# SyncE instead of ScalarE waits for the stores of three stages, and the last places of two stages carry no expert rows

### What does this kernel compute?

```python
u, v, q, k, vv, qm, gates = in_proj(x, w_in, ...)             # project
g_out  = spatial_gate(u, v, w_s, b_s)                         # local
m_out  = mem_attend(qm, mk, mv)                               # local
sb_out = sb_prompt(q, k, vv, bias)                            # prompt attention (sb_sample for the sample)
z = (gates[:, :, 0] * (g_out @ w_br_g) + gates[:, :, 1] * (sb_out @ w_br_sb)
     + gates[:, :, 2] * (m_out @ w_br_m))                     # sum
x = layer_norm(ALPHA * x + z @ w_out)                         # mix
x = layer_norm(ALPHA * x + peer(x))                           # route, then the expert rows
# peer: for each token and each of 8 heads the 16 best of 16384 experts:
#   hid = u_tab[idx] . x;  y += softmax(top) * gelu(hid) * v_tab[idx]
```

### What does the change do?

In project, local and prompt attention ScalarE no longer waits for the last stores; the `Store` object is returned, and SyncE waits on it in the next stage: ahead of its loads in local and in prompt attention and in sample attention, and in sum between the load of the spatial gate's result and the loads of the attentions' results. The tiles that the stores read (`stage`, `oT`) are allocated first in their stage. The function that spreads the rows leaves the last 4 places of sum and the last 3 of mix empty and spreads the same number of rows over the others.

```diff
@@ -156,9 +156,12 @@
     def __init__(self, peer, shares, limit):
         self.peer, self.shares, self.limit = peer, shares, limit
 
+    QUIET = dict(sum=4, mix=3)
+
     def steps(self, stage, i, places):
-        n = self.shares[stage]
-        return (i + 1) * n // places - i * n // places
+
+        n, filled = self.shares[stage], places - self.QUIET.get(stage, 0)
+        return (i + 1) * n // filled - i * n // filled if i < filled else 0
 
     def scalar(self, act, stage, i, places):
 
@@ -208,9 +211,9 @@
     chunks = [(c, min(512, T - c)) for c in range(0, T, 512)]
     ph, xT, x_loaded = own.ph, own.xT, own.x_loaded
     with ph.ctx:
+        stage = [ph.sb(f"st{i}", [P, 512]) for i in range(4)]
         memT = ph.sb("memT", [P, KD, NMEM]) if g == 0 else None
         wbuf = [own.w0 or ph.sb("w0", [P, KD, UW]), ph.sb("w1", [P, KD, UW])]
-        stage = [ph.sb(f"st{i}", [P, 512]) for i in range(4)]
         bank = [ph.ps(f"b{i}", [P, 512]) for i in range(4)]
         mem_loaded = sem("mem_loaded")
         w_loaded = [own.w0_loaded, sem("w1_loaded")]
@@ -322,12 +325,13 @@
                 act.wait_ge(evacuated, 4 + j + 1)
                 stored.start(act, j % 4, dst, stage[j % 4][:, 0:n])
                 bg.scalar(act, "project", j + 1, len(jobs) + 1)
-            stored.wait_all(act)
 
         @block.vector
         def _(v):
             for j in range(len(jobs) + 1):
                 bg.vector(v, "project", j, len(jobs) + 1)
+
+        return stored
 
 
 class LocalAhead:
@@ -374,7 +378,7 @@
         sp.dma_start(self.mv[:], self.dr["mv"].rearrange("m p c -> p m c")).then_inc(self.const_loaded, 16)
 
 
-def local_branches(nc, block, sem, dr, bg, g, tile0, tiles, own, following):
+def local_branches(nc, block, sem, dr, bg, g, tile0, tiles, own, projected, following):
 
     ph, ident, ones, tril, ws, bs = own.ph, own.ident, own.ones, own.tril, own.ws, own.bs
     lng, lnb, mkT, mv = own.lng, own.lnb, own.mkT, own.mv
@@ -410,6 +414,7 @@
 
         @block.sync
         def _(sp):
+            projected.wait_all(sp)
             if g == 0:
                 own.load_memory(sp)
             following.load(sp)
@@ -553,7 +558,8 @@
                 t = tile0 + n
                 mstored.start(act, s, dr["mT"][:, :, t * P:(t + 1) * P].rearrange("b p n -> p b n"), mout[s][:])
                 bg.scalar(act, "local", 5 * n + 4, places)
-            mstored.wait_all(act)
+
+        return mstored
 
 
 class PromptAhead:
@@ -591,17 +597,17 @@
                      .rearrange("t p c -> p t c")).then_inc(self.head_loaded[s], 16)
 
 
-def attend_prompt(nc, block, sem, dr, bg, g, tile0, tiles, own, following):
+def attend_prompt(nc, block, sem, dr, bg, g, tile0, tiles, own, mixed, following):
 
     ph, ident, neg, bias, qh, kh, vh = own.ph, own.ident, own.neg, own.bias, own.qh, own.kh, own.vh
     const_loaded, head_loaded, HR = own.const_loaded, own.head_loaded, own.HR
     RING = 4
     with ph.ctx:
+        oT = [ph.sb(f"oT{i}", [P, tiles * P]) for i in range(2)]
         positive = [ph.sb(f"positive{i}", [P, 512]) for i in range(RING)]
         soft = [ph.sb(f"soft{i}", [P, 512]) for i in range(RING)]
         sums = [ph.sb(f"sums{i}", [P, 512]) for i in range(2)]
         aT = [ph.sb(f"aT{i}", [P, 512]) for i in range(2)]
-        oT = [ph.sb(f"oT{i}", [P, tiles * P]) for i in range(2)]
         z = [ph.ps(f"z{i}", [P, 512]) for i in range(RING)]
         aT_ps = [ph.ps(f"aTp{i}", [P, 512]) for i in range(2)]
         o_ps = [ph.ps(f"o{i}", [P, P]) for i in range(2)]
@@ -628,6 +634,7 @@
 
         @block.sync
         def _(sp):
+            mixed.wait_all(sp)
             for h in range(HR, HEADS):
 
                 sp.wait_ge(summed, last_piece[(h - HR + 1) * tiles - 1] + 1)
@@ -790,7 +797,8 @@
             copy(N - 1)
             for k in range(N - 2, N):
                 keep(k)
-            o_stored.wait_all(act)
+
+        return o_stored
 
 
 def layer_norm_steps(prefix):
@@ -851,7 +859,7 @@
                 .then_inc(self.w_loaded[u % 3], 16)
 
 
-def gated_sum(nc, block, sem, dr, bg, g, T, cols, chunks, zT, own, following):
+def gated_sum(nc, block, sem, dr, bg, g, T, cols, chunks, zT, own, attended, following):
 
     NC = len(chunks)
     ph, bgate, xT, wbuf = own.ph, own.bgate, own.xT, own.wbuf
@@ -879,6 +887,7 @@
             if not own.loaded_ahead:
                 own.load(sp)
             sp.dma_start(brT[:, 0:GG, :], dr["gT"][:, :, cols].rearrange("b p n -> p b n")).then_inc(branches_loaded, 16)
+            attended.wait_all(sp)
             sp.dma_start(brT[:, GG:GG + HEADS, :], dr["sbT"][:, :, cols].rearrange("b p n -> p b n")).then_inc(branches_loaded, 16)
             sp.dma_start(brT[:, GG + HEADS:, :], dr["mT"][:, :, cols].rearrange("b p n -> p b n")).then_inc(branches_loaded, 16)
             for u in range(2, 2 * len(pairs)):
@@ -1176,7 +1185,7 @@
                 bg.vector(v, "route", i, places)
 
 
-def attend_sample(nc, block, sem, dr, bg, side):
+def attend_sample(nc, block, sem, dr, bg, side, attended):
 
 
 
@@ -2239,23 +2249,23 @@
 
             local_own = LocalAhead(nc, next(sides), sem("local"), dr, g)
             gate.leave_vector(block)
-            project(nc, block, sem("project"), dr, bg, g, tile0, tiles, project_own, local_own)
+            projected = project(nc, block, sem("project"), dr, bg, g, tile0, tiles, project_own, local_own)
             gate.close(block, vector_left=True)
             prompt_own = PromptAhead(nc, next(sides), sem("prompt"), dr, g, tile0, prompt_tiles)
-            local_branches(nc, block, sem("local"), dr, bg, g, tile0, tiles, local_own, prompt_own)
+            mixed = local_branches(nc, block, sem("local"), dr, bg, g, tile0, tiles, local_own, projected, prompt_own)
             gate.close(block)
             if sampling:
-                attend_prompt(nc, block, sem("prompt"), dr, bg, g, tile0, prompt_tiles, prompt_own, None)
+                attended = attend_prompt(nc, block, sem("prompt"), dr, bg, g, tile0, prompt_tiles, prompt_own, mixed, None)
                 gate.close(block)
-                attend_sample(nc, block, sem("sample"), dr, bg, next(sides))
+                attend_sample(nc, block, sem("sample"), dr, bg, next(sides), attended)
                 gate.close(block)
                 whole, zT, sum_own = merged(next(sides))
             else:
                 whole, zT, sum_own = merged(next(sides))
-                attend_prompt(nc, block, sem("prompt"), dr, bg, g, tile0, prompt_tiles, prompt_own, sum_own)
+                attended = attend_prompt(nc, block, sem("prompt"), dr, bg, g, tile0, prompt_tiles, prompt_own, mixed, sum_own)
                 gate.close(block)
             mix_own = MixAhead(nc, next(sides), sem("merge"), dr, g, MIX_PARTS_AHEAD[g])
-            gated_sum(nc, block, sem("merge"), dr, bg, g, T, cols, chunks, zT, sum_own, mix_own)
+            gated_sum(nc, block, sem("merge"), dr, bg, g, T, cols, chunks, zT, sum_own, attended, mix_own)
             gate.close(block)
             route_own = RouteAhead(nc, next(sides), sem("merge"), dr, g)
             mix_and_norm(nc, block, sem("merge"), dr, bg, g, tile0, tiles, zT, mix_own, route_own)
```

### Where does the old version spend its time?

How to read it: one execution, slowest core, us unless ns; L and a number is a source line. 1 busy time by engine, 2 the same in 40 slices (tenths; PEclk the granted TensorE clock), 3 DMA queues, 4 the chain that set the end, 5 groups by cost and what they waited for, 6 DMA issues and landing times. The chain is left out here.

```text
span 4665.6 us, 38503 instructions
## 1 busy us (share of the span) xinstructions
PE 3341.9 (72%) x10704; PEld 1763.7 (38%) x10704; DVE 3076.5 (66%) x5905; ACT 1059.8 (23%) x2156; POOL 1362.7 (29%) x1280
## 2 busy tenths in 40 slices
PE   8779985557968895565454548966947778777876
PEld 7467642344535343343111113423423333333322
DVE  0121268996776878997565657888686766756754
ACT  1220111352211011465232222221111111111121
POOL 0000023332323233311111113433344444444442
PEclk9889997678989996676666669978979889999899
DMA  5345489788999999766999998999889999999988
GB/s 208 120 145 188 152 340 390 269 293 334 380 384 362 349 379 384 268 229 248 412 365 402 413 354 328 389 364 362 334 341 421 421 421 421 421 421 421 421 359 331
DMA packets 312718, 1579.70 MB, mean 339 GB/s; under 512 B 36728, under 2 KB 96300, under 8 KB 156015
## 3 DMA queue, kind: packets, MB, share of 16 engines
q0 software_dynamic: 158288, 1151.42, 61.9%
q1 hardware_dynamic: 123710, 377.41, 21.3%
q10 hardware_dynamic: 30560, 49.03, 2.8%
HBM read 1526.49 MB, written 50.99 MB: 338 GB/s over the span
## 5 line engine op out<-in xcount | busy, mean ns | idle before, releaser
L1722 POOL DMA_INDIRECT peer_row<-in_peer_uv,peer_staged x608 | 727.4, 1196 | 1910.7 <-DVE peer_y L1929 1822.6
L1913 DVE SCALAR_TENSOR_TENSOR peer_row<-peer_row,peer_x 128x1024 f32<-128x1024 f32 x608 | 741.4, 1219 | 216.9 <-DMA peer_row<-in_peer_uv,peer_staged 168.5
L1929 DVE SCALAR_TENSOR_TENSOR peer_y<-peer_row,peer_coef,peer_y 128x1024 f32<-128x1024 f32 x608 | 777.0, 1278 | 0.0
L2093 PE MATMUL tail_y<-peer_row,tail_diag 128*128 128x512 f32 x960 | 479.5, 658 | 199.3 <-ACT tail_diag L2106 199.3
L2093 PE MATMUL tail_y<-tail_row,tail_diag 128*128 128x512 f32 x960 | 466.1, 644 | 132.2 <-ACT tail_diag L2106 132.2
L903 PE MATMUL gs_gp<-gs_xT,gs_w 128*128 128x256 f32 (+2 forms) x1152 | 398.7, 501 | 47.2 <-ACT gs_gate L928 19.5
L279 PE MATMUL pr_b<-pr_xT,pr_w 128*128 128x256 f32 (+2 forms) x1152 | 384.5, 497 | 64.6 <-DMA pr_w<-in_w_in 40.3
L2093 PEld LDWEIGHTS tail_y<-peer_row,tail_diag 128*128 128x128 f32 x960 | 197.1, 211 | 481.0 <-issue 276.4
L2054 POOL DMA_INDIRECT peer_row<-in_peer_uv,tail_staged x240 | 270.9, 1129 | 331.9 <-PE tail_y L2093 265.3
L2054 POOL DMA_INDIRECT tail_row<-in_peer_uv,tail_staged x240 | 273.8, 1141 | 297.0 <-PE tail_y L2093 251.5
L2093 PEld LDWEIGHTS tail_y<-tail_row,tail_diag 128*128 128x128 f32 x960 | 193.9, 206 | 403.6 <-issue 231.1
(11 more groups left out here) (217 smaller groups left out, 4304.5 us busy)
## 6 DMA issues: line engine op xcount, KB each, us to landing
sa_kc<-in_cache_k SPq DMA_DIRECT2D x128, 512.0 KB, 13.4
sa_vc<-in_cache_v SPq DMA_DIRECT2D x128, 512.0 KB, 8.6
pr_w<-in_w_in SPq DMA_DIRECT2D x27, 2048.0 KB, 10.7
gs_w<-in_w_gate SPq DMA_DIRECT2D x36, 1024.0 KB, 9.2
rt_w<-in_w_q SPq DMA_DIRECT2D x24, 1024.0 KB, 8.9
gs_w<-in_w_br SPq DMA_DIRECT2D x24, 512.0 KB, 6.4
gs_w<-in_w_br SPq DMA_DIRECT2D x12, 1024.0 KB, 7.1
mx_w<-in_w_out SPq DMA_DIRECT2D x12, 1024.0 KB, 11.1
```

Of the source, the lines that this page charges most:

```text
L1722: pool.indirect_dma_start(out=self.row[b][:], out_offset=None, in_=dr["peer_uv"], in_offset=bass.IndirectOffsetOnAxis(ap=self.staged[slot] ...
L1913: v.scalar_tensor_tensor(out=self.row[b][:, 0:D], in0=self.row[b][:, 0:D], scalar=1.0, in1=self.x1[:], op0=ALU.mult, op1=ALU.mult, accum_o ...
L1929: v.scalar_tensor_tensor(out=self.y[:], in0=self.row[b][:, D:2 * D], scalar=self.coef[:, col:col + 1], in1=self.y[:], op0=ALU.mult, op1=AL ...
L2093: done = pe.matmul(part[:], diag[r % (2 * ROWS)][:], row[place(j, k)][:, D + hf * 512:D + (hf + 1) * 512], start=j == start and k == 0, st ...
```

### How fast was the old version?

| | |
|---|---|
| time, median of 3 runs | 4660.1 us (4658.03 to 4674.28) |
| span of the profiled execution | 4665.6 us |
| busy: TensorE / VectorE / ScalarE / GpSimd | 72% / 66% / 23% / 29% of the span |
| DMA | 1579.70 MB, mean 339 GB/s |
| mean granted TensorE clock | 0.840 |

### What did the forecast say?

The prediction had TensorE and VectorE sharing the pace where the change acts, with little slack for rows. From 4660 us it took 13 for stores and 8 for sum, giving 4639 us, range 4615 to 4664.

### Faster or slower?

Change in run time: +0.38%.

| | before | after |
|---|---|---|
| time, median of 10 runs each | 4659.38 us (4649.5 to 4674.28) | 4682.48 us (4674.29 to 4688.82) |
| ratio after / before, 95% interval | | 1.0038 (1.0025 to 1.0051) |
| span of the profiled execution | 4665.6 us | 4681.1 us |
| busy TensorE / VectorE | 3341.9 / 3076.5 us | 3353.4 / 3076.9 us |

What follows compares the result with a forecast made beforehand.

Steps and rivals of the forecast that it cites:

- the stores: Gates after project (3 us) and prompt attention (9 us), plus the first group's short gates: 12 to 14 us less, counted 13.
- the empty places of sum: Gate behind sum: of TensorE's 40.7 us wait for VectorE's rows, much returns as jobs started late; 8 us less.
- those of mix: Empty places at the end of mix: the same rows stand ahead of the last norms, so nothing was counted.
- The adverse case named beside the forecast: Rowless jobs of both groups: row-bound VectorE idles, about 10 us each beyond what the gates return; kernel takes 4668 us.

### Why was the prediction wrong?

The forecast was 4639 us: 13 us less for the stores, 8 us less for the empty places of sum, nothing for those of mix. The kernel took 4682.48 us, about 18 us more than before by the ratio and above the range's 4664 us.

**The main cause.** The empty places take away time in which rows were done, and the rows cannot be done elsewhere any faster. In the last group's sum the 96 rows took 343.0 us before and 342.0 us after, packed into 21 places instead of 25; 24.9 us without rows then followed, and the stage with its gate grew from 343.3 to 366.9 us, by 23.6 us. With sum's empty places alone in the kernel before, that stage took 366.9 us too and the kernel was slower by 0.21% (0.10 to 0.32%); with the stores' waits moved alone the stage took 344.1 us.

**The step that failed.** TensorE waited 40.7 us at the gate behind sum. The prediction took that as time to be had, let much of it return as jobs that start late, and counted 8 us won. The way was seen, its size was not: the waiting at that gate did fall to 4.7 us, and the wait inside sum grew from 19.5 to 62.4 us, so all of it came back. What made it come back is that idle VectorE time was read as room for more rows. In 100 us of the last group's sum VectorE was busy for 90.3 us, and its waits there in the kernel before are one group (total us, times, longest us):

```profile
DVE peer_row L1913 <- DMA peer_row<-in_peer_uv,peer_staged: 9.1, 9, 2.5
```

So 9.1 us of the 9.7 us were waits for rows that had not been gathered yet, and no room. In the last group the rows took 342.0 us in 21 places as against 343.0 us in 25, and the 24.9 us without rows came on top. In the second group the rows could be packed, to 239.2 us after 252.9 us, but 19.7 us without rows followed, and the stage took 258.9 us after 253.3 us. That difference is within what two traces differ by: two kernels that do the same up to there took 258.9 and 252.8 us. Where 8 us had been counted as won, the last group's sum alone lost 23.6 us.

**VectorE was taken as the pace, and it was half of it.** With half the columns on VectorE the rows took 315.4 us (kernel before) and 312.6 us (changed kernel); with half the bytes gathered in the changed kernel, 306.4 us. The limits lie close together, so most idle time of VectorE between the jobs was time in which it waited for rows that the DMA engines, 91% busy, had not brought. The adverse case named beside the forecast, VectorE idle in the jobs without rows, is what happened in the last group; it was priced at about 10 us a group for both groups, and the last group's sum lost 23.6 us net, the second group's nothing clear.

**Mix was counted as nothing, and it cost.** The reason given was that the same rows still stand ahead of the last norms. With sum's empty places and mix's rows spread out, the two mix stages took 74.9 and 104.9 us; with mix's empty places as well, 79.4 and 110.1 us, 9.7 us more, about what they took before sum was changed (79.3 and 111.6 us). In the last group's mix VectorE does the same work either way, but packed rows waited 9.4 us for their gathers instead of 2.4 us. So mix's empty places gave back the one thing that sum's had won for it. What sum's had won in the last group was mostly TensorE's clock: TensorE no longer stood still for 23.8 us ahead of the last group's mix, and its first eight matmuls took 3.70 us at a granted clock of 1.00 instead of 6.55 us at 0.68. In time, taking mix's empty places out of the changed kernel brought it from a ratio of 1.0038 (1.0025 to 1.0051) to 1.0006 (0.9992 to 1.0020). That is about 15 us, more than the 9.7 us of the mix stages; the profile of the kernel without them also has a second-group sum of 252.8 us against 258.9 us, although the two kernels do the same up to there. That part was not settled.

**The stores went the right way, by less.** With the stores' waits moved alone the kernel took 0.9990 (0.9979 to 1.0001) of the time before: about 5 us less where 13 us had been counted, and not clear of no difference. In the changed kernel ScalarE's 8.47 us of waiting at the last group's project gate became 0.86 us and local began sooner, but local then took 5.1 us longer: it is VectorE's stage, as the prediction had said, and VectorE still had rows of project to finish. The stage that reads the attention's results still waits for the store: the first branch product of sum waited 29.2 us for its loads in three stages after, 19.6 us before. In the second group alone VectorE's wait behind prompt attention fell from 8.9 to 3.3 us, and TensorE's wait for these loads rose from 7.0 to 14.4 us.

By the ratios the parts add up roughly: stores -5 us, sum's empty places +10 us, both together about +3 us, and mix's empty places bring it to +18 us. Each of these is uncertain by 5 to 7 us. Against the forecast that is about 18 us too good a price for sum, 15 us for mix and 8 us for the stores.

### What carries over to other kernels?

An engine that waits at a gate is not losing time if the engine it waits for is doing shared work that must be done somewhere: ask first whether that work can go faster elsewhere. That the filler work (here the expert rows) runs up to the gate does not answer it, since work that is spread to the last place always does. What answers it is what the engine that does the filler waits for between its jobs. Here VectorE waited for gathered rows (23.9 us in the last group's sum) and, behind the first job, hardly for TensorE, with VectorE busy 280 of 343 us and the DMA engines 92%. Closer packing then only makes it wait for the rows, so spread them to the last place. The one long wait for TensorE in that stage, 27.8 us ahead of the first branch product, is where more rows might have been done; no run tried that. A wait for a store that moves to the engine which issues the next stage's loads gave little here, since the next stage reads that store first or is paced by the engine that had been busy all along.

### What did the runs show of the hardware?

Two things were not expected. First, halving VectorE's instructions of a row (from 1.22 and 1.28 us to 0.69 and 0.75 us) shortened the last group's sum by only 27 us: in the kernel before, VectorE then waited 90.5 us of the stage for rows, with the DMA engines at 388 GB/s and a share of 0.96. The Trainium skill, "DMA: Bandwidth & Descriptors", section "Where 436 GB/s comes from", puts the ceiling of the 16 ports at 435 GB/s; the tail, which does little but gather, reached 421 GB/s in the slices of the profile's page, which agrees with a ceiling close above. The same section of the Trainium skill says that for transfers between HBM and SBUF the HBM side, at about 358 GB/s, binds; the 388 and 421 GB/s measured here lie above that, and the measurement decides.

Second, a stall costs TensorE more than the stall. Behind the 17.44 us stall in sum the next 16 matmuls took 9.29 us instead of the 7.03 us of the undisturbed ones, and the granted clock shows why; these are windows of the changed kernel in the stall, just behind it, and after that (window, its length, busy us of TensorE, of its weight loads, of VectorE, ScalarE and GpSimd, then granted clock, DMA share, GB/s):

```profile
2881.00:2898.00 17.00, 0.42 (x1) 0.00 (x0) 16.76 (x20) 1.39 (x2) 6.00 (x5) 0.65 0.66 242
2899.00:2904.00 5.00, 5.00 (x7) 2.09 (x8) 4.97 (x9) 1.10 (x1) 1.21 (x3) 0.58 0.91 357
2904.00:2908.00 4.00, 4.00 (x11) 1.73 (x10) 4.00 (x5) 0.00 (x0) 1.78 (x2) 1.00 0.74 250
```

The granted clock is 0.58 in the 5 us behind the stall, mostly at the lower level of 1.2 GHz, and 1.00, 2.4 GHz, in the 4 us after. The Trainium skill, "TensorE: Matmul & The Clock Gate", "Part 1: The HAM clock gate", says that the clock has these two levels and that an idle array falls to the lower one; the trace agrees. Over the last group's sum TensorE was busy 274.46 + 22.75 = 297.2 us after against 290.36 us before, for the same matmuls. In that stage the rows set the length, so these 7 us are not shown to cost time; in the last group's mix, where VectorE waited for TensorE's first products, the same effect did cost: eight matmuls took 6.55 us behind a 23.8 us wait, and 3.70 us behind one of 1.83 us.
